# A selection matrix copied later, and a recurrence's output normed, gated, turned and split by chunks of 128 tokens

**Trace summary.** How to read it: one execution, slowest core, us unless ns; L and a number is a source line. 1 busy time by engine, 2 the same in 40 slices (tenths; PEclk the granted TensorE clock), 3 DMA queues, 4 the chain that set the end, 5 groups by cost and what they waited for, 6 DMA issues and landing times.

```text
span 1515.3 us, 21877 instructions
## 1 busy us (share of the span) xinstructions
PE 1409.5 (93%) x8173; PEld 1229.3 (81%) x8173; DVE 1084.6 (72%) x1568; ACT 833.9 (55%) x1149; POOL 57.6 (4%) x58
## 2 busy tenths in 40 slices
PE   1998899999999989899999998987999999999997
PEld 1987488999988977799999997766888888888886
DVE  3489865665567867565555877747988988988986
ACT  2454354444336754353343574433877877887884
POOL 0000000000001121000000013010000000000000
PEclk9999699999999989999999998997999999999999
DMA  7445023455554510355555450024988988988983
GB/s 265 139 167 193 2 92 131 143 191 195 184 183 136 171 67 1 112 167 181 181 195 188 134 168 29 10 88 178 406 316 306 376 318 306 379 310 311 378 314 118
DMA packets 162962, 292.74 MB, mean 193 GB/s; under 512 B 6832, under 2 KB 78924, under 8 KB 162764
## 3 DMA queue, kind: packets, MB, share of 16 engines
q1 hardware_dynamic: 162336, 291.08, 54.9%
q10 hardware_dynamic: 556, 0.67, 0.1%
HBM read 290.69 MB, written 1.05 MB: 193 GB/s over the span
## 4 chain that ended last, share of the span: by engine, by line
PE 81%; DVE 12%; ACT 4%; issue 3%; POOL 1%; DVEq 0%; ACTq 0%; POOLq 0%
PE bank L529 23%; PE bank L531 22%; PE bank L530 22%; DVE weights_split L1865 3%; PE bank L1166 2%; DVE arena L2043 2%; PE bank L980 1%; PE bank L989 1%; PE bank L1239 1%; PE bank L995 1%; PE bank L663 1%; PE bank L643 1%; PE bank L1007 1%; PE bank L1216 1%; ACT weights_split L1392 1%
## 5 line engine op out<-in xcount | busy, mean ns | idle before, releaser
L1865 DVE TENSOR_TENSOR weights_split<-weights,weights_split 128x1024 fp32r<-128x1024 f32 (+4 forms) x266 | 304.3, 1186 | 194.9 <-ACT weights_split L1392 194.8
L1392 ACT ACTIVATE weights_split<-weights 128x1024 fp32r<-128x1024 f32 (+4 forms) x266 | 258.5, 1022 | 296.1 <-PE bank L531 295.7
L529 PE MATMUL bank<-features_split,weights_split 128*128 128x256 f32 x912 | 262.8, 288 | 15.4 <-DVE weights_split L1865 6.5
L530 PE MATMUL bank<-features_split,weights_split 128*128 128x256 f32 x912 | 260.6, 286 | 0.0
L531 PE MATMUL bank<-features_split,weights_split 128*128 128x256 f32 x912 | 260.4, 286 | 0.0
L529 PE MATMUL bank<-weights_split,features_split 128*128 128x512 f32 (+3 forms) x560 | 218.1, 390 | 12.5 <-DVE features_split L2424 4.6
L531 PE MATMUL bank<-weights_split,features_split 128*128 128x512 f32 (+3 forms) x560 | 214.5, 383 | 0.0
L530 PE MATMUL bank<-weights_split,features_split 128*128 128x512 f32 (+3 forms) x560 | 214.4, 383 | 0.0
L529 PEld LDWEIGHTS bank<-features_split,weights_split 128*128 128x128 f32 x912 | 177.4, 195 | 20.0 <-DVE weights_split L1865 8.2
L530 PEld LDWEIGHTS bank<-features_split,weights_split 128*128 128x128 f32 x912 | 177.5, 195 | 0.5
L531 PEld LDWEIGHTS bank<-features_split,weights_split 128*128 128x128 f32 x912 | 177.5, 195 | 0.0
(11 more groups left out here) (357 smaller groups left out, 2273.8 us busy)
## 6 DMA issues: line engine op xcount, KB each, us to landing
weights<-in_moe_gate_dram SPq DMA_DIRECT2D x26, 1024.0 KB, 7.1
weights<-in_moe_up_dram SPq DMA_DIRECT2D x24, 1024.0 KB, 6.9
weights<-in_moe_down_dram SPq DMA_DIRECT2D x24, 1024.0 KB, 7.1
weights<-in_w_in_dram SPq DMA_DIRECT2D x20, 1024.0 KB, 5.0
weights<-in_w_up_dram SPq DMA_DIRECT2D x16, 1024.0 KB, 5.1
weights<-in_w_down_dram SPq DMA_DIRECT2D x16, 1024.0 KB, 4.8
weights<-in_w_out_dram SPq DMA_DIRECT2D x12, 1024.0 KB, 4.9
weights<-in_ffn_gate_dram SPq DMA_DIRECT2D x11, 1024.0 KB, 5.1
```

The lines of the kernel that those rows point to most:

```text
L529: pe.matmul(ps, lhs(0), rhs(0), start=start, stop=False, skip_group_check=shared)
L530: pe.matmul(ps, lhs(0), rhs(1), start=False, stop=False, skip_group_check=shared)
L1392: do(act.activation(split_flat(j)[:, 0, part], raw_flat(j)[:, part], ACT.Copy), "hi", j, b)
L1865: do(dve.tensor_tensor(split_flat(j)[:, 1, part], raw_flat(j)[:, part], split_flat(j)[:, 0, part].bitcast(F32), ALU.subtract), "lo", j)
```

**Old kernel.**

| | before |
|---|---|
| median of 3 runs | 1518.14 us (1516.08 to 1520.73) |
| the profiled execution | 1517.12 us, its span 1515.3 us |
| TensorE busy | 1409.5 us (93%) |
| VectorE busy | 1084.6 us (72%) |
| ScalarE busy | 833.9 us (55%) |
| GpSimd busy | 57.6 us (4%) |
| chain that ended last | PE 81%, DVE 12%, ACT 4%, issue 3%, POOL 1% |

**Task.**

```python
def rmsnorm(x, g):
    xf = x.astype(jnp.float32)
    var = jnp.mean(xf * xf, axis=-1, keepdims=True)
    return (xf * lax.rsqrt(var + EPS) * g.astype(jnp.float32)).astype(x.dtype)

# first block
    y = rmsnorm(h, norm_mix_g[l]) @ w_in[l]
...
# gated_deltanet, both layers of the second block
    o = chunk_gated_delta_rule(q, k, v, g, beta)
    o = rmsnorm_2(o, onorm_g) * jax.nn.silu(heads(z).astype(F32))
    return o.reshape(B, T, DN_WIDTH).astype(dt)
...
# hybrid_mixer
    return jnp.concatenate([o_dn, o_fx, o_pl], axis=-1) @ w_out
```

**Modification.** GpSimd's copy of the selection matrix goes behind the roots of the first two norms; TensorE waits for it before its first use, and ScalarE before it writes the tile that shares the matrix's place. In the recurrence's tail, square, sum, root, scale, gate, turn and split are each done for one chunk of 128 tokens at a time; chunk 0's turn is moved ahead of the products with feature block 5, and each last product waits for its own chunk's split.

```diff
--- before.py
+++ after.py
@@ -889,6 +889,7 @@
 
                     def decay_rows():
                         pe.wait_ge(*after("read", "cum", l))
+                        pe.wait_ge(*after("heads_selected"))
                         for b in range(3):
                             ps = open_side("grow", l, b)
                             for c in range(2):
@@ -1068,6 +1069,13 @@
                     out_rows(0, w0, (6,), (0, 1), first=True)
                     pe.wait_ge(*after("read", "state", l))
 
+                    def out_turned(t):
+                        pe.wait_ge(*after("dn_out", l, t))
+                        ps = open_bank("dnoT", l, t)
+                        for c in range(3):
+                            mm = pe.transpose(ps[:, c * P:(c + 1) * P], O[:, t, c * P:(c + 1) * P], ident)
+                        mm.then_inc(*cpe.mark("filled", "dnoT", l, t))
+
                     def half(h):
                         return slice(64 * (h % 2), 64 * (h % 2) + HD)
 
@@ -1087,23 +1095,18 @@
                     pe.wait_ge(*after("read", "vn1", l))
                     per_head("o1", lambda h: AQ[:, system(1, h), 1, :], lambda h: VN[:, 1, hs(h)])
                     pe.wait_ge(*after("read", "fx_o", l, 2))
+                    out_turned(0)
                     out_rows(0, w0, (5,), (0, 1)).then_inc(*cpe.mark("slot", j0))
                     j1, w1_ = weights("wout2")
                     out_rows(1, w1_, (6, 7, 4, 5), (0, 1), first=True).then_inc(*cpe.mark("slot", j1))
-                    pe.wait_ge(*after("dn_out", l))
-                    for b in range(2):
-                        ps = open_bank("dnoT", l, b)
-                        for c in range(2 * b, min(2 * b + 2, 3)):
-                            for t in range(TT):
-                                mm = pe.transpose(ps[:, (c % 2) * S + t * P:(c % 2) * S + (t + 1) * P],
-                                                  O[:, t, c * P:(c + 1) * P], ident)
-                        mm.then_inc(*cpe.mark("filled", "dnoT", l, b))
-                    pe.wait_ge(*after("read", "dnoT", l, 1))
+                    out_turned(1)
+                    pe.wait_ge(*after("read", "dnoT", l, 0))
                     for c in range(2):
                         j, w = weights("wout2")
                         for t in range(TT):
                             if l == 0 and c == 1 and t == 1:
                                 first_half_raw(6)
+                            pe.wait_ge(*after("read", "dnoT", l, t))
                             out_rows(c, w, (0, 1, 2, 3), (t,), last=True)\
                                 .then_inc(*cpe.mark("filled", "wout2", l, c, t))
                         cpe.also("slot", j)
@@ -1500,6 +1503,7 @@
                     high(2)
                     for t in range(TT):
                         copy_out(XV[:, t, i * 512:(i + 1) * 512], psum("xv", i, t)[:, :], "xv", i, t)
+                act.wait_ge(*after("heads_selected"))
                 for b in range(4):
                     copy_out(QKT[:, 2 * b:2 * b + 2, :], two(psum("qkT", b)), "qkT", b)
                 attention(0, AH)
@@ -1663,9 +1667,11 @@
                     copy_out(VN[:, 0, :], psum("vn0", l)[:, 0:HW], "vn0", l)
                     copy_out(SST[:, :, :], psum("state", l)[:, 0:3 * HD].rearrange("p (a b) -> p a b", a=3), "state", l)
                     copy_out(O[:, 0, :], psum("o0", l)[:, 0:HW], "o0", l)
+                    own()
+                    do(act.activation(SQ[:, 0, 0:HW], O[:, 0, :], ACT.Square), "o_sq", l, 0)
                     copy_out(VN[:, 1, :], psum("vn1", l)[:, 0:HW], "vn1", l)
                     act.wait_ge(*after("read", "o1", l))
-                    do(act.activation(SQ[:, :, 0:HW], O[:, :, :], ACT.Square), "o_sq", l)
+                    do(act.activation(SQ[:, 1, 0:HW], O[:, 1, :], ACT.Square), "o_sq", l, 1)
                     if l == 1:
                         act.dma_start(G2, A["norm2_2"][1].partition_broadcast(P)).then_inc(gain_in, 16)
                     if l == 0:
@@ -1777,8 +1783,6 @@
                 do(pool.memset(PW[:, :, :, :], 0.0), "poolw_zero")
                 do(pool.memset(ROWS2[:, :, :].bitcast(F32), 0.0))
                 do(pool.memset(GP[:, :, :], 0.0), "rows_zero")
-                pool.wait_ge(select_in, 16)
-                do(pool.tensor_copy(SEL[:, :, :], SELF), "select")
                 pool.wait_ge(*cpool.last())
 
                 def power(n, need, *name, at=0):
@@ -1793,6 +1797,8 @@
 
                 for i in range(2):
                     power(2, ("ms", i), "rstd", i)
+                pool.wait_ge(select_in, 16)
+                do(pool.tensor_copy(SEL[:, :, :], SELF), "heads_selected")
                 for i in (2, 3):
                     deferred(i, "rs", i)
                 pool.wait_ge(wide_in, 16 * 5)
@@ -1827,7 +1833,8 @@
                     do(pool.tensor_tensor(YP[64:128, 1, :], SA[64:128, 1, 16:], poolinv[64:128, 1, :], ALU.mult))
                     pool.wait_ge(*cpool.last())
                     do(pool.tensor_tensor(YP[:, :, :], YP[:, :, :], XP[:, :, 16:], ALU.subtract), "pooled", l)
-                    power(12, ("o_ms", l), "o_rstd", l)
+                    for t in range(TT):
+                        power(NH, ("o_ms", l, t), "o_rstd", l, t, at=NH * t)
                     if l == 0:
                         deferred(6, "rs", 6)
                     else:
@@ -2397,6 +2404,31 @@
                     def parity(v, par):
                         return v.rearrange("p (g two c) -> p g two c", two=2, c=HD)[:, :, par, :]
 
+                    def out_squares(t):
+                        at = slice(NH * t, NH * t + NH)
+                        dve.wait_ge(*after("o_sq", l, t))
+                        do(dve.tensor_reduce(SS[:, at], h6(SQ[:, t, 0:HW]), AX.X, ALU.add))
+                        own()
+                        do(dve.tensor_scalar(MS[:, at], SS[:, at], 1.0 / HD, EPS, ALU.mult, ALU.add), "o_ms", l, t)
+
+                    def out_scaled(t):
+                        dve.wait_ge(*after("o_rstd", l, t))
+                        v = h6(O[:, t, :])
+                        do(dve.tensor_tensor(v, v, RS[:, NH * t:NH * t + NH].unsqueeze(2).broadcast_to([P, NH, HD]),
+                                             ALU.mult))
+                        own()
+                        do(dve.tensor_tensor(O[:, t, :], O[:, t, :], ZAB[:, t, 0:HW], ALU.mult), "dn_out", l, t)
+
+                    def out_split(t):
+                        dve.wait_ge(*after("filled", "dnoT", l, t))
+                        ps = three(psum("dnoT", l, t))
+                        dst = CAT[:, :, 0:3, t * P:(t + 1) * P]
+                        do(dve.tensor_scalar(dst[:, 0], ps, col("dn_onorm_2", l), None, ALU.mult))
+                        own()
+                        do(dve.scalar_tensor_tensor(dst[:, 1], ps, col("dn_onorm_2", l), dst[:, 0].bitcast(F32),
+                                                    ALU.mult, ALU.subtract), "read", "dnoT", l, t)
+
+                    out_squares(0)
                     for par in range(2):
                         eg = SM[:, 9, 6:12].rearrange("p (g two) -> p g two", two=2)[:, :, par].unsqueeze(2)\
                             .broadcast_to([P, 3, HD])
@@ -2407,22 +2439,14 @@
                            "read", "ks", l, par)
                     own()
                     do(dve.tensor_tensor(BV[:, 1, :], BV[:, 1, :], VN[:, 1, :], ALU.subtract), "bv1", l)
+                    out_scaled(0)
                     dve.wait_ge(*after("filled", "o1", l))
                     do(dve.tensor_tensor(O[:, 1, :], psum("o1", l)[:, 0:HW], O[:, 1, :], ALU.add), "read", "o1", l)
-                    dve.wait_ge(*after("silu_z", l))
-                    head_squares("o", SQ, NH, HD)
+                    out_split(0)
+                    out_squares(1)
                     low(1)
-                    head_scale("o", O, 1.0, NH)
-                    own()
-                    do(dve.tensor_tensor(O[:, :, :], O[:, :, :], ZAB[:, :, 0:HW], ALU.mult), "dn_out", l)
-                    for b, n in ((0, 2), (1, 1)):
-                        dve.wait_ge(*after("filled", "dnoT", l, b))
-                        ps = psum("dnoT", l, b)[:, 0:n * S].rearrange("p (a b) -> p a b", a=n)
-                        dst = CAT[:, :, 2 * b:2 * b + n, :]
-                        do(dve.tensor_scalar(dst[:, 0], ps, col("dn_onorm_2", l), None, ALU.mult))
-                        own()
-                        do(dve.scalar_tensor_tensor(dst[:, 1], ps, col("dn_onorm_2", l), dst[:, 0].bitcast(F32),
-                                                    ALU.mult, ALU.subtract), "read", "dnoT", l, b)
+                    out_scaled(1)
+                    out_split(1)
                     low(1)
                     if l == 0:
                         dve.wait_ge(*after("x_final", 1))
```

**Outcome.**

| | before | after |
|---|---|---|
| median | 1517.11 us (4 runs, 1514.61 to 1520.73) | 1493.96 us (4 runs, 1491.89 to 1497.79) |
| the profiled execution's span | 1515.3 us | 1490.5 us |

A forecast was written before the change was run, and what follows sets the result against it. At the start everything waits for GpSimd; in the recurrence's tail TensorE is the limit. Savings of 12.3 and 6.5 us, 18.8 in all, from 1518.1 gave 1499.3 us, range 1495 to 1504.5.

The forecast's parts named there:

- the tails' size: Recurrence's tail: 3.5 us a layer saved, less some 0.2 for one more change between turns and products, about 6.5 in both.
- The start: First norm to first projection matmul: roots start at about 12.3 us instead of 24.57, 12.3 us less, VectorE's chain unchanged.
- The tails' pauses: Recurrence's tail: TensorE's two waits a layer, 1.15 us before the turns and 2.32 before the last output products, get hidden.
- the turns: Recurrence's tail, TensorE: the turns number the same after the change.
- The way to slower: Weight loads swallow the start's gain; VectorE's wait for ScalarE's square delays second chunk's products 1.5 us a layer: 1521 us; slower's chance 0.02.

**Why the prediction was right about the waits and wrong in the tails' size.**

**What made the kernel faster.** Two waits of TensorE were removed, and with them two stretches of half speed. The first projection matmul comes 12.6 us earlier, since GpSimd's copy of the selection matrix no longer holds the first norm's roots until a DMA that they don't need has come. In each of the two layers the recurrence's tail is 5.6 us shorter: 4.0 in which TensorE waited or turned, and 1.6 because the matmuls behind the pause no longer run at a granted clock of 0.50. 12.6 and 11.2 make 23.8 by the traces; the medians differ by 23.15, and the spans of the two profiled executions by 24.8. What differs between these two executions besides lies mostly in other half-speed stretches, which stand at different places in them. One of them stands out: behind the second layer's tail the clock was at 0.50 for 20.5 us before and for 23.9 after, and 1.3 us of the lead were lost there. In all four profiled executions with the tail by chunks this stretch lasted 23.9 us or longer, in the two without 20.5; whether the chunks bring that was not tested.

**The start: right.** The forecast was that the roots would start at 12.3 us and the first projection matmul come 12.3 earlier, VectorE's chain between them unchanged. It came 12.64 earlier in the change, of which 0.48 is the mean squares themselves being ready sooner (11.60 against 12.08), and 12.3 with the copy moved alone. That the weight loads would not become a new wait held too: the high part of the next block that had to be loaded waited for a matmul, not for its DMA.

**The tails' pauses: right in kind.** The forecast was that the first half would be normed under running products, that the second half's smaller root (1.7 us estimated, 1.33 measured, against 3.19 for both) would end in time, and that its split would hide behind the first half's last products. In the trace of after TensorE has no idle time left at its turns (its transposes of the recurrence's output). With the tail by chunks alone, the copy left ahead of the roots, the kernel took 1504.97 us against 1519.51.

**The tails' size: wrong.** The step "3.5 us a layer, less some 0.2 for one more change between turns and products: about 6.5 in both" gave 3.3 us a layer where 5.6 were won, 11.2 in both. It had no term for TensorE's clock. Most of the miss is the granted clock. The trace of before had it: behind the pause, from 634.6 to 638.0 us, the clock was 0.50 and the matmuls started every 0.43 us instead of 0.23, so the first 24 output products after the pause took 7.2 us instead of 5.6, in the second layer likewise. The forecast read TensorE's idle time and not the speed of the products behind it. With a pause put back by another wait (3.63 us, the instructions otherwise those of the change), the first layer's 24 products took 7.18 us again, the second layer's 5.58; a pause of 1.36 us left them at 5.57 in both.

The Trainium skill's page "TensorE: Matmul & The Clock Gate" (section "What's actually happening") says that TensorE's slow clock is the default and that activity releases the fast one, and lists two states, 1.2 and 2.4 GHz. On the two levels the traces agree: behind these pauses the granted clock falls to 0.50 or stays at 1.00.

The smaller part of the miss is the turns. The forecast took them to cost the same, since they number the same. Before, they and the waits around them held 4.74 us between two products that start 0.23 apart otherwise. Split in two groups of three between products, they cost 0.25 more than that distance ahead of the last output products (981.29 to 981.76) and 0.27 behind the recurrence's last product (from its start to the next product 1.53 instead of 1.26). So 4.0 us a layer went, not 3.3: here three turns within a stream of products overlapped with them, where the six in the pause had taken 0.87 us by themselves.

**The range.** It ended at 1495, 1.0 us above the measured median. It was laid around a sum that had no term for the clock, so it had no room on that side for a part of 3.2 us.

**The way to slower.** It was that the weight loads would swallow the start's gain and VectorE's wait for chunk 0's square hold back chunk 1's products. Neither showed. In the first layer after, VectorE's sum and mean of chunk 0's squares end at 601.94, and it still idles 1.09 us until the products that it reads next are there, at 603.03.

**What to carry to other kernels.**

Where an engine works in program order, look for a long DMA wait that stands ahead of a short operation that others wait for; here one copy behind the first roots instead of ahead of them brought the first projection 12.3 us forward. When a pause of TensorE is to be removed, read the granted clock and the matmuls' distance behind the pause as well as the pause: in the kernel before, the products behind it ran at half speed for 3.4 us in both layers, 1.6 us more per pause. Work that waits for a whole result is worth doing by halves where the first half comes early and other products stand in between.

**What the runs showed of the hardware.**

In the first layer before, the half-speed stretch began after the products had resumed (at 633.40; the clock fell at about 634.6), not in the pause; so the idle time and its second price stand in different rows of a profile. The same pause of 3.63 us was followed by such a stretch in one layer and not in the other. What decides between them was not settled.

The Trainium skill's page "TensorE: Matmul & The Clock Gate" (section "Wait — 56ns, not 53.3ns?") gives 426.7 ns from start to start at half speed and 215.7 at full for 512 columns. At half speed this case agrees (0.43 us); at full it shows about 0.23, and for this kernel that is the number to use.

GpSimd's root took 0.70 us for 2 columns, 1.33 for 6, 3.19 for 12 and 4.17 for 24: from 6 to 12 it took 2.4 times as long, from 12 to 24 only 1.3 times. A straight line between 2 and 12 had given 1.7 for 6. Why it bends was not tried.
